# Twenty-one bias rows, each copied 128 times: from one SBUF partition, or from a small DRAM table

**Trace summary.** The page is one execution under the profiler, slowest core; times in us unless marked ns, Lnnn a source line. Parts: engine busy times, 40 slices in busy tenths (PEclk is TensorE's granted clock), DMA queues, the critical chain, the costliest instruction groups (busy, mean ns, idle before and its releaser), DMA issues.

```text
span 2854.3 us, 43665 instructions
## 1 busy us (share of the span) xinstructions
PE 2809.5 (98%) x17530; PEld 2502.9 (88%) x17530; DVE 1867.3 (65%) x1995; ACT 1250.5 (44%) x1159; POOL 63.3 (2%) x112
## 2 busy tenths in 40 slices
PE   7999999999999999999999999999999999999998
PEld 6878888888889988888888999988888888888996
DVE  7556555577665688877777445575555765657686
ACT  5345446633453435544444333433334343434442
POOL 0000000000000000000000000000000000000100
PEclk9999999999999999999999999999999999999999
DMA  8995444455446555555555545555554466555863
GB/s 238 198 201 179 156 148 161 157 192 177 169 177 236 206 213 195 183 189 183 184 191 179 222 177 200 200 177 186 182 190 166 168 210 208 189 197 184 294 231 132
DMA packets 94078, 544.17 MB, mean 191 GB/s; under 512 B 11128, under 2 KB 25592, under 8 KB 33552
## 3 DMA queue, kind: packets, MB, share of 16 engines
q1 hardware_dynamic: 84768, 511.01, 50.3%
q0 software_dynamic: 9200, 31.54, 6.2%
HBM read 519.44 MB, written 23.00 MB: 190 GB/s over the span
## 4 chain that ended last, share of the span: by engine, by line
PE 92%; DMA 3%; DVE 2%; ACT 2%; issue 1%; SPq 0%; DVEq 0%; POOLq 0%; ACTq 0%
PE gemm L484 45%; PE gemm L487 23%; PE mix L477 3%; PE mix L479 3%; PE mix L478 3%; PE gemm L479 2%; PE gemm L477 2%; PE gemm L478 2%; PE mix L484 2%; DMA raw<-wstream 2%; PE mix L487 1%; PE mix L746 1%; DMA arena<-gate_scratch 1%; PE mix L584 1%; ACT whi L931 1%
## 5 line engine op out<-in xcount | busy, mean ns | idle before, releaser
L484 PE MATMUL gemm<-HX,whi 128*128 128x512 f32 x5600 | 1974.0, 399 | 8.2 <-DVE arena L1394 4.2
L487 PE MATMUL gemm<-HX,wlo 128*128 128x256 f32 x5600 | 1514.0, 281 | 0.0
L931 ACT ACTIVATE whi<-raw 128x2048 fp32r<-128x2048 f32 x470 | 899.4, 1915 | 1308.4 <-DMA raw<-wstream 1306.2
L1369 DVE TENSOR_TENSOR wlo<-raw,whi 128x2048 fp32r<-128x2048 f32 x470 | 1076.2, 2290 | 382.7 <-ACT whi L931 381.9
L484 PEld LDWEIGHTS gemm<-HX,whi 128*128 128x128 f32 x5600 | 1037.0, 188 | 238.7 <-issue 8.7
L487 PEld LDWEIGHTS gemm<-HX,wlo 128*128 128x128 f32 x5600 | 1058.2, 189 | 29.3 <-issue 0.7
L1394 DVE TENSOR_REDUCE arena<-gemm 128x256 f32<-128x512 f32 (+1 forms) x173 | 119.4, 690 | 277.5 <-PE gemm L484 277.3
L477 PE MATMUL mix<-ACTH,whi 128*128 (+1 forms) x528 | 149.4, 283 | 0.0
L478 PE MATMUL mix<-ACTL,whi 128*128 (+1 forms) x528 | 149.4, 283 | 0.0
L479 PE MATMUL mix<-ACTH,wlo 128*128 (+1 forms) x528 | 149.4, 283 | 0.0
L477 PE MATMUL gemm<-OH,whi 128*128 128x256 f32 x384 | 108.7, 283 | 0.0
(11 more groups left out here) (351 smaller groups left out, 2538.5 us busy)
## 6 DMA issues: line engine op xcount, KB each, us to landing
raw<-wstream SPq DMA_DIRECT2D x470, 1024.0 KB, 4.8
scratch<-gate_scratch POOLq DMA_DIRECT2D x12, 512.0 KB, 5.5
gate_scratch<-scratch SPq DMA_DIRECT2D x32, 128.0 KB, 4.7
GL<-gate_scratch POOLq DMA_DIRECT2D x8, 512.0 KB, 5.3
gate_scratch<-arena SPq DMA_DIRECT2D x32, 128.0 KB, 4.6
bias_scratch<-arena POOLq DMA_DIRECT2D x21, 192.0 KB, 9.0
btile<-bias_scratch POOLq DMA_DIRECT2D x21, 128.0 KB, 2.4
XT<-xT SPq DMA_DIRECT2D x4, 512.0 KB, 9.1
```

What stands on the lines that cost most here:

```text
L484: return pe.matmul(bank.rearrange("p (c t) -> p c t", c=2), whi[slot][:, w], mx, start=first, stop=last)
L487: return pe.matmul(bank[:, 0:T], wlo[slot][:, w], mh, start=False, stop=False)
L931: f(whi[slot][:, :], raw[slot][:, :], ACT.Copy).then_inc(s["hi_ready"], 1)
L1369: tt(wlo[slot][:, :], raw[slot][:, :], whi[slot][:, :].bitcast(F32), ALU.subtract).then_inc(s["lo_ready"], 1)
```

**Starting point.**

| what | value |
|---|---|
| median of three runs (lowest, highest) | 2860.66 us (2857.5, 2861.65) |
| the profiled execution: time, span | 2856.11 us, 2854.3 us |
| PE, DVE, ACT, POOL busy | 98%, 65%, 44%, 2% |
| chain that ended last: PE, DMA, DVE, ACT | 92%, 3%, 2%, 2% |
| `raw<-wstream`, 1024 KB, x470: median to landing | 4.8 us |
| `bias_scratch<-arena`, 192 KB, x21: median to landing | 9.0 us |
| `btile<-bias_scratch`, 128 KB, x21: median to landing | 2.4 us |
| L383 issues: first and last start | 36.6 us, 222.9 us |

**Computes.**

```
def dsa_attention(q, k, v, q_idx, k_idx, w_idx, bias_table):
    ...
        bias = bias_table[t5_bucket_2(tq[None, :, None] - sel)].transpose(0, 3, 1, 2)
        logits = jnp.where(valid[:, None], logits + bias, -jnp.inf)
...
def reference(x, norm_attn, w_in, ...):
    x = first_block(x, norm_attn, w_in, ...)
    return second_block(x, norm_w_2, w_in_2, ...)
```

**Patch.** The 21 rows are first stored once, as a table of 21 x 384 values in DRAM, and GpSimd waits for that store. Each of the 21 copies then reads its row 128 times from the table and not from an SBUF partition; destination, size, order and the wait after each are as before. ScalarE's wait at L1087 is now for the store of the table, since nothing reads the rows in SBUF after that.

```
+    row_d = nc.dram_tensor("row_scratch", (N_BROW, SEG), F32, kind="Internal").ap()
...
             pool.wait_ge(s["bias_evac"], 1)
 
+            pool.dma_start(row_d, brow[0:N_BROW, 0:SEG]).then_inc(s["row_out"], 16)
+            pool.wait_ge(s["row_out"], 16)
             for row in range(N_BROW):
-                pool.dma_start(bias_d[row:row + 1, :, 0:SEG], brow[row:row + 1, 0:SEG].unsqueeze(1).to_broadcast([1, P, SEG])
+                pool.dma_start(bias_d[row:row + 1, :, 0:SEG], row_d[row:row + 1, :].unsqueeze(1).to_broadcast([1, P, SEG])
                                ).then_inc(s["bias_out"], 16)
                 pool.wait_ge(s["bias_out"], 16 * (row + 1))
...
-            act.wait_ge(s["bias_out"], 16 * N_BROW)
+            act.wait_ge(s["row_out"], 16)
```

More of the change, by code:

```diff
@@ L233, in halves @@
             return bank.rearrange("p (c t) -> p t c", c=2)
-        names = """gains_in ones_in const_in tab_in bias_rows bias_evac bias_out
+        names = """gains_in ones_in const_in tab_in bias_rows bias_evac row_out bias_out
             sq_ready sq_sum acc_ready xg_ready xg_h xg_l f_taps hp_ready rstd_ready ss_ready ln_ready fin_out hh_ready h_ready
```

**After the run.** The edit hardly moved the run time (-0.38%).

| kernel | median, us | runs (lowest to highest) |
|---|---|---|
| before | 2859.72 | 6 (2857.5 to 2861.65) |
| after | 2848.05 | 6 (2846.0 to 2853.03) |

The ratio is 0.9962, with a 95% interval of 0.9952 to 0.9972: the change saves 11.7 us, 8 to 14 by the interval.

A forecast was written before the change was run, and what follows sets the result against it. TensorE was taken to bound the kernel; of 9.0 us lost from 36 to 232 us (7.5 idle, 1.5 clock), about 7 would come back, giving 2853.7 us, with a range of 2849 to 2860 us.

The forecast's parts named there:

- The main cause: GpSimd's 21 copies, 36 to 232 us: sixteen engines wait on one SBUF partition, so copies hold 51.3% of engine time.
- the ring of four weight slots: 36 to 232 us: the ring absorbs most of the weights' delay; TensorE loses 7.5 us idle and 1.5 us of clock.
- That it reaches the end: After the copying stretch: TensorE bounds all that follows, so the gain of about 7 us should reach the end.
- What was off the path: Table store and its wait (a few us of GpSimd), earlier first bias load and ScalarE's earlier release: all off the path.
- the size of the loss, 9.0 us: TensorE's loss from 36 to 232 us before the change: 7.5 us of idle time plus 1.5 us of clock.
- 2 of the 9.0 us would remain: About 7 of the 9.0 us come back, since a burst of ScalarE's own work near 165 us remains.
- A third, without effect: Copies from DRAM: each 192 KB lands in about 3 to 4 us, the whole set takes some 75 us.

**Why the prediction had the cause right and the size too small.**

**The main cause.** Each of the 21 bias copies read one SBUF partition 128 times. A packet of 4608 bytes took a DMA engine 2.2 us in the median, where one from DRAM takes 0.18 us, so the copies held half of all DMA engine time from 36 to 232 us, and loads of weight blocks landed in 9.4 us, where they now take 4.9. With the SBUF source alone put back into the changed kernel it took 2861.16 us; with every row spread over four SBUF partitions, and no read from DRAM at all, it took 2847.1 us, as fast as the change (2848.05). So it is the reading of one partition by sixteen engines that cost 11.7 us, and DRAM is only one way round it. By its packet counts, the kernel with four partitions also used four engines for a copy and not sixteen, so it doesn't tell whether fewer engines at one partition would have done as well.

**Where late weights became lost time.** The prediction said that the ring of four weight slots absorbs most of the delay, and that what TensorE loses is its idle time and a little clock. That held. With ten of the rows still copied from the one partition, crowding the engines until about 130 us, TensorE lost 0.4 us in that time, and the kernel took 2849.47 us. The cost lay mainly in two places behind it, of which the prediction named the first. A burst of ScalarE's own work near 165 us, which began late because a weight block was late, delayed an eviction (in the profiled execution before, 2.2 us of idle time, and then 1.5 us at the lower clock). And four blocks of small matmuls near 200 us use up a weight block in 2.9 us, where others take 5.7, and then stand still for weights (3.4 of the 4.1 us idle in that window). The ring had not been run down step by step: when these four blocks began, VectorE had the first weight block ready 4.8 us ahead of TensorE before the change and 5.0 us ahead after it. At the third of them the lead was 0.1 us before and 2.8 us after.

**That it reaches the end.** Right for the medians, which differ by 11.7 us. In the profiled pair the lead was 9.0 us at 219 us, 9.7 us at 408 us, and still 10.2 us near 2620 us, where VectorE's last gate work starts (2630.76 and 2620.60 us). Only behind that did it shrink to 3.1 us, most of it in four gate loads of the profiled execution after, which was the slowest of its six.

**What was off the path.** The prediction put the table's store, the bias loads' start and ScalarE's earlier release off the path. For the bias loads and the release this held. With 13 copies made twice, so that the bias loads start at 230.5 us, nearly as late as before the change (232.2), the kernel still took 2847.97 us. ScalarE's last wait before the instruction that the changed wait guards, at 417.3 us, was 2.1 us for a matmul, long after the copies. The store is part of every fast kernel here. With the source put back and the store kept, the ratio to before was 1.0009 (1.0000 to 1.0018), so whether it costs a microsecond or two beside slow copies is open.

**The step that failed: the size of the loss, 9.0 us.** It was summed from one profiled execution (7.5 us of idle time and 1.5 us of clock), and that one was mild: 2856.11 us, where the median was 2859.72. With only the source put back, another execution, of 2859.69 us, lost 9.9 us of idle time and 2.9 us of clock in the same windows, 12.8 us together. Some 0.9 us of loss stays after the change. Take the rest off either execution, and both come to the median after, 2848.05: 2856.11 - 8.1 is 2848.0, and 2859.69 - 11.9 is 2847.8. So the loss in this stretch is most of what set the two apart. That the kernel before loses as much in its median execution is not shown, since one of its executions was profiled. The page before gave a hint: the profiled execution's own time lay 1.4 to 5.5 us below the three timed runs. It did not show where.

**The second step that failed: 2 of the 9.0 us would remain.** The prediction let ScalarE's burst go on costing time. With weights on time the burst begins 5.5 us earlier (156.6 us, where it was 162.1), and TensorE is not idle at all from 134 to 183 us. What remains of the loss is 0.9 us, at the small matmuls. The stall behind ScalarE's burst was the end of the same late load, and had no cost of its own.

By this count the gain, 11.7 us and not 7, was set too small by about 3.6 us in the first step (2859.72 - 2856.11) and 1.1 us in the second. The other 0.9 us between 2853.7 and 2848.05 is a lower median before: 2859.72 us with six runs, 2860.66 with three.

**A third, without effect.** The prediction had a copy from DRAM land in 3 to 4 us and the set take 75 us; they take 5.3 us and 115 us. The weights landed in 4.9 us all the same, where it had about 5.

The Trainium skill, page "DMA: Bandwidth & Descriptors", section "Queues, rings and completion order", says that each DMA engine takes turns between its queues packet by packet. The delay measured here fits that, though no record shows the turns themselves: beside 4 MB of slow packets in one queue, the weight blocks of the other, 35 MB, landed in 9.4 us, and beside quick ones in 4.9 us.

**What to carry to other kernels.**

What a transfer cost the others here was the engine time that it held. Bytes and landing times did not tell it: 34 copies of 5.4 us from DRAM cost nothing that could be measured, and 21 copies of 9.0 us from one partition cost 11.7 us, though both sets were under way for about 190 us. So look at a queue's share in the DMA view beside its megabytes. When many copies are made of one row, do not let sixteen engines read one partition: a table in DRAM, and four partitions read by four engines, gave the same time here. When a gain is summed from idle times of a single profiled execution, hold that execution's time against the median first. Before a stall is put down to the engine that it shows up at, see whether that engine itself started late behind a load.

**What the runs showed of the hardware.**

A copy of 192 KB out of one SBUF partition landed in 9.0 us (8.7 to 9.5 us), beside the weight stream, out of four partitions in 5.2 us, and out of DRAM in 5.3 us (medians). Sixteen engines at one partition together got 1.0 to 1.6 times what a single engine got. Before the change the 196,608 bytes of a copy took 4.8 to 7.5 us from the first packet's start to the last one's end, 26 to 41 GB/s. An engine that read one of four partitions moved a packet of 4608 bytes in 178 ns, 26 GB/s. The Trainium skill, page "SBUF — State Buffer", section "Door 1: The DMA port swizzle", states that a transfer's rate depends on how many of the sixteen ports its partitions reach, and gives 27.6 GB/s measured for four partitions behind one port. An estimate from that page is 196,608 bytes / 27.6 GB/s = 7.1 us, to which the section "Anatomy of one DMA" of "DMA: Bandwidth & Descriptors" adds some 2 us of fixed time; the landing of 9.0 us agrees. By the first page's table the four partitions used here lie behind four ports. The same estimate with four times the rate is 3.8 us, and 5.2 us were measured, so there the measurement decides. No run here tells the port from the partition.

Up to 232 us TensorE's clock fell in two profiled executions, each time behind idle time. Before the change, the chain of waits shows TensorE waiting 2.2 us for the eviction that ended at 174.8 us, and behind it matmul pairs every 0.64 us until 178.4 us, then every 0.35 us:

```profile
176.45 0.43 PE gemm L484
176.88 0.21 PE gemm L487
177.09 0.43 PE gemm L484
...
179.05 0.12 PE gemm L487
179.17 0.23 PE gemm L484
179.40 0.12 PE gemm L487
179.52 0.23 PE gemm L484
```

That is about half speed, and the trace's clock record has 0.5, the 1.2 GHz level, for these 3.4 us. With the source put back it fell behind a wait of 3.8 us at the same eviction, and once more at the small matmuls, where TensorE waited 5.6 us in two parts. Before the change 3.4 us in two parts, at the same place, left it at 1.00. With weights on time the longest wait was 0.9 us, and the clock stayed at 1.00 in all windows up to 232 us.
